# Attention phases of a three-layer transformer kernel: order of transposes and values, and banks of the scores

## The edit

Three things change. The scores of the heads lie in banks 2, 3 and 5 in turn (`n % 3`), not in 2, 3, 5 and 7, and the scores of a pair wait until VectorE has read the head two before the pair's first one (the first head of the pair before), not the last head of the pair before that. The six transposes of a pair stand together, ahead of the values, the first head's in bank 4 and the second's in bank 7. So the values of step m stand directly ahead of the scores of step m+1. ScalarE's copies follow the same order.

```diff
--- before.py
+++ after.py
@@ -489,7 +489,7 @@
 
         def score_bank(n):
 
-            return ((2, 3), (5, 7))[n // 2 % 2][n % 2]
+            return (2, 3, 5)[n % 3]
 
         def exp_count(n):
             return 2 * n + 2 + min(max(n - 15, 0), 8)
@@ -885,8 +885,8 @@
             def scores(pair):
 
                 n0 = pair[0].n
-                if n0 >= 4:
-                    pe.wait_ge(s_logit, 2 * n0 - 4)
+                if n0 >= 2:
+                    pe.wait_ge(s_logit, 2 * n0 - 2)
                 if pair[0].kind == "swa" and pair[0].i == 0:
                     pe.wait_ge(s_rope, 5)
                 if pair[0].kind == "dsa":
@@ -907,12 +907,10 @@
                                             start=False, stop=bool(lo))
                         ins.then_inc(s_score, 1)
 
-            def transposes(a, b=4):
+            def transposes(a, b):
                 pe.wait_ge(s_prob, 2 * a.n + 2)
-                if b == 6 and a.n >= 2:
-                    pe.wait_ge(s_o, a.n // 2)
-                if b == 4 and a.n >= 1:
-                    pe.wait_ge(s_pt, a.n)
+                if a.n >= 2:
+                    pe.wait_ge(s_pt, a.n - 1)
                 for j in range(3):
                     last = pe.transpose(banks[:, b, j * P:(j + 1) * P], logit[:, a.n % KEPT, j * P:(j + 1) * P], ident)
                 last.then_inc(s_tr, 1)
@@ -946,11 +944,10 @@
                     for step in between.get(2 * m, []) + between.get(2 * m + 1, []):
                         step()
                     if 1 <= m <= len(pairs):
-                        transposes(pairs[m - 1][0])
+                        transposes(pairs[m - 1][0], 4)
+                        transposes(pairs[m - 1][1], 7)
                     if m >= 2:
                         values(pairs[m - 2])
-                    if 1 <= m <= len(pairs):
-                        transposes(pairs[m - 1][1], 6 if m == 1 else 4)
                 after()
 
             def out_open():
@@ -1569,7 +1566,7 @@
 
             def attend(heads, between):
 
-                def transposed(a, b=4):
+                def transposed(a, b):
                     act.wait_ge(s_tr, a.n + 1)
                     act.activation(logit[:, a.n % KEPT, :], banks[:, b, 0:TRI], ACT.Copy).then_inc(s_pt, 1)
 
@@ -1581,14 +1578,13 @@
                     for step in between.get(2 * m, []) + between.get(2 * m + 1, []):
                         step()
                     if 1 <= m <= len(pairs):
-                        transposed(pairs[m - 1][0])
+                        transposed(pairs[m - 1][0], 4)
+                        transposed(pairs[m - 1][1], 7)
                     if m >= 2:
                         a = pairs[m - 2][1]
                         at = (a.n // 2 % 2) * T
                         act.wait_ge(s_pv, a.n + 1)
                         act.activation(a.out, banks[:, 6, at:at + T], ACT.Copy).then_inc(s_o, 1)
-                    if 1 <= m <= len(pairs):
-                        transposed(pairs[m - 1][1], 6 if m == 1 else 4)
 
             def ffn(name, conv):
                 u0 = U[name]
```

## The program it belongs to

```python
s = jnp.einsum('bqhd,bkhd->bhqk', qi, k, preferred_element_type=jnp.float32) * scale
s = s + ci[..., :, None] - cum[..., None, :]
s = jnp.where(kpos[None, :] <= qpos[:, None], s, -jnp.inf)
p = jax.nn.softmax(s, axis=-1)
return jnp.einsum('bhqk,bkhd->bqhd', p.astype(v.dtype), v)
```

## Where the time went without the edit

| what | value |
|---|---|
| time, median of 3 runs | 1247.74 us (1246.8 to 1252.13) |
| time of the profiled execution | 1252.38 us |
| its span | 1250.8 us |
| TensorE (PE) busy | 1226.8 us, 98% |
| VectorE (DVE) busy | 822.0 us, 66% |
| ScalarE (ACT) busy | 286.7 us, 23% |
| chain that ended last: PE, DMA, DVE, ACT | 92%, 3%, 2%, 2% |
| the attention's transposes (L917), 120 of them | 273 ns in the median; PE idle before them 2.7 us 16 times ("issue"), 1.5 us 4 times (DVE L1929) |
| the attention's values (L933), 80 | 404 ns; PE idle before them 3.5 us 19 times ("issue") |
| the attention's scores (L899), 160 | 374 ns; PE idle before them 5.1 us 14 times ("issue"), 1.7 us once (DVE L1952), 0.8 us 3 times (DVE L1917) |

### One profiled run, no edit

One profiled execution on the slowest core, in us unless ns is written; L12 is line 12 of the kernel. 1 busy time (PEld: TensorE's weight loads), 2 busy tenths in 40 slices (PEclk: granted clock), 3 DMA queues, 4 the chain that ended last, 5 costly groups with the idle time before them and its releaser, 6 DMA issues.

```text
span 1250.8 us, 28608 instructions
## 1 busy us (share of the span) xinstructions
PE 1226.8 (98%) x11372; PEld 977.0 (78%) x11372; DVE 822.0 (66%) x1863; ACT 286.7 (23%) x756; POOL 78.0 (6%) x135
## 2 busy tenths in 40 slices
PE   7999999999999999999999999999999999999997
PEld 3688888999999867789999998887656876556654
DVE  6365564888888645646677676975547568556765
ACT  4232303112111413640000004466300000000002
POOL 0010000000000010000000000100010000000030
PEclk9999999999999999999999999999999999999999
DMA  9999984577777583045777786598599999999993
GB/s 352 413 399 415 352 300 136 180 273 272 267 273 271 213 309 126 23 169 183 285 255 265 273 307 231 200 417 225 193 394 411 413 408 408 408 421 406 409 406 132
DMA packets 74183, 368.79 MB, mean 295 GB/s; under 512 B 8355, under 2 KB 8611, under 8 KB 49338
## 3 DMA queue, kind: packets, MB, share of 16 engines
q1 hardware_dynamic: 56594, 271.22, 57.4%
q0 software_dynamic: 17520, 96.64, 20.1%
HBM read 347.76 MB, written 20.06 MB: 294 GB/s over the span
## 4 chain that ended last, share of the span: by engine, by line
PE 92%; DMA 3%; DVE 2%; ACT 2%; issue 1%; DVEq 0%; SPq 0%; POOLq 0%; POOL 0%; ACTq 0%
PE banks L1007 21%; PE banks L737 19%; PE banks L994 12%; PE banks L1439 9%; PE banks L1331 9%; PE banks L1414 4%; PE banks L1075 2%; PE banks L762 2%; PE banks L856 2%; PE banks L816 2%; PE banks L1321 2%; PE banks L899 1%; DMA side<-ada 1%; PE banks L917 1%; PE banks L933 1%
## 5 line engine op out<-in xcount | busy, mean ns | idle before, releaser
L1876 DVE CUSTOM_DVE_ANT_0 side<-side 128x1024 f32<-128x1024 f32 x128 | 151.1, 1220 | 34.4 <-DMA side<-ada 34.3
L737 PE MATMUL banks<-h,ring 128*128 128x256 f32 x768 | 171.0, 381 | 0.0
L737 PEld LDWEIGHTS banks<-h,ring 128*128 128x128 f32 x768 | 145.1, 190 | 23.4 <-issue 4.3
L994 PE MATMUL banks<-arena,ring 128*128 128x256 f32 x704 | 160.2, 381 | 0.0
L994 PEld LDWEIGHTS banks<-arena,ring 128*128 128x128 f32 x704 | 130.5, 191 | 16.9 <-issue 1.4
L1331 PE MATMUL banks<-ring,arena 128*32 128x256 f32 (+1 forms) x1064 | 89.6, 469 | 0.8 <-ACT arena L1783 0.8
L737 PE MATMUL banks<-arena,ring 128*128 128x256 f32 x384 | 84.6, 381 | 0.8 <-DVE arena L2170 0.6
L1007 PEld LDWEIGHTS banks<-h,ring 128*128 128x128 f32 x672 | 81.5, 192 | 2.0
L1007 PE MATMUL banks<-arena 128*128 128x128 f32 x672 | 81.9, 276 | 0.0
L737 PEld LDWEIGHTS banks<-arena,ring 128*128 128x128 f32 x384 | 72.6, 190 | 12.0 <-DVE x L1971 1.0
L1007 PE MATMUL banks<-arena,ring 128*128 128x128 f32 x672 | 81.9, 275 | 0.0
(11 more groups left out here) (378 smaller groups left out, 1769.5 us busy)
## 6 DMA issues: line engine op xcount, KB each, us to landing
ring<-stream SPq DMA_DIRECT2D x247, 512.0 KB, 5.5
ring<-experts SPq DMA_DIRECT2D x96, 1024.0 KB, 16.7
side<-ada POOLq DMA_DIRECT2D x64, 1024.0 KB, 7.6
side<-experts SPq DMA_DIRECT2D x24, 1024.0 KB, 18.5
arena<-experts SPq DMA_DIRECT2D x8, 1024.0 KB, 19.3
yrows<-side POOLq DMA_DIRECT2D x1, 6144.0 KB
hrows<-side POOLq DMA_DIRECT2D x1, 5632.0 KB
arena<-lasts SPq DMA_DIRECT2D x8, 512.0 KB, 19.6
```

The source lines that it names most:

```text
L737: last = pe.matmul(bank(u, a, a + T), ring[:, s, (k0 + kc) * P:(k0 + kc + 1) * P], moving[:, kc, :], start=(kc == 0), stop=(kc == kn - 1))
L994: last = pe.matmul(banks[:, 4 + c // 2, (c % 2) * T:(c % 2 + 1) * T], ring[:, s, c * P:(c + 1) * P], hid[:, j % 2, :], start=False, stop=F ...
L1876: dve.tensor_tensor_reduce(weights, weights, cond[:, 0 if layer0 else 1, :], 1.0, 0.0, ALU.mult, ALU.add, accum_out=msum[:, n:n + 1]).then ...
```

## Measured

Slower: a run takes 1.4% more time than it did.

| kernel | median of 4 runs | lowest to highest |
|---|---|---|
| before, timed beside it | 1248.97 us | 1246.8 to 1252.13 us |
| changed | 1267.89 us | 1263.98 to 1269.38 us |

The ratio is 1.0144, with a 95% interval of 1.0128 to 1.016. The spans of the two profiled executions are 1250.8 and 1267.5 us, 16.7 us apart.

A forecast was written before the change was run, and what follows sets the result against it. The prediction took TensorE to bound the kernel (busy 98% of the span). Its terms, 6.0 + 2.1 + 1.4 + 1.5 - 1.5 = 9.5 us of added time, led to 1257 us, range 1252.5 to 1261.5 us.

The forecast's parts named there:

- The repeated steps: Pairs 5 to 7 of the second attention, 4 to 7 of the third: scores start 0.85 us later each, 6.0 us.
- The first attention: Scores at 99.45 and 114.97 us would wait for VectorE's reads, which are late because of dot products; together 2.1 us.
- The ends of the second and third attention: Steps with no scores left wait for the second head's softmax ahead of the values: 0.7 us in each of two attentions.
- the early scores of the second and third another 1.5 us or so: Early scores of the second and third attention: claimed to cost another 1.5 us or so.
- switches saved elsewhere give back 1.5 us: Switches between matmul shapes saved on TensorE elsewhere: claimed to give back 1.5 us.
- a switch between matmul shapes: One of two 0.17 us idle times on TensorE per step removed, in 17 steps: 2.9 us saved at most.
- The prediction's way to the other side: In the attentions, VectorE's reads seldom hold the scores and only the switches count: 1245 us.

## Review

### Why the prediction was wrong

The direction was right, the size was not: 1257 us was predicted, at most 1261.5 us, and 1267.89 us was measured. In the attentions the change cost 17.8 us: 7.4 at the start of the third, 5.6 in seven repeated steps, 2.1 in waits of the first, 1.7 at the ends of the second and third, and 1.0 in the early part of the second.

**The main cause of the outcome: with three banks the scores wait for VectorE's read of a head scored just before.** With the banks cut to three and nothing else changed, the kernel took 1263.5 us against 1251.23 us: 12 us, two thirds of the loss; TensorE waited 11.2 us for that read. In the full change it waited 14.5 us. The other third of the loss came with the new order, which moved the start of that read back by 0.34 us in each repeated step (4.93 us with three banks alone, 5.27 us in the full change) and made the ends of two attentions longer, and with 1.5 us of clock that varied between executions.

**The repeated steps were sized rightly.** The prediction added 0.85 us for each of seven steps, 6.0 us, because the values now stand directly ahead of the scores, release VectorE, and VectorE must read a head before the scores may start. The trace shows 0.96 us of idle time in a step of the second attention, which grew from 4.39 to 5.27 us; three such steps together lost 2.56 us and four in the third attention 3.05 us, 5.6 us in all. When the third attention was given eight rows for the softmax, so that VectorE need not wait for the values, the step fell to 4.24 us. The Trainium skill, in Perfetto Trace Analysis, section Optimization Strategy, says that a gap repeated on the engine that should be saturated can mean too little SBUF or PSUM for the next tile. By that rule, the trace agrees: with six rows and four banks the gap was not there, with six rows and three banks it was, and with eight rows and three banks it was gone.

**The first attention was sized rightly too,** 2.1 us predicted and 2.23 us measured, though the waits stood elsewhere. The prediction took the wait of the third and fourth pair; in fact the second pair's wait of 1.59 us came first and left 0 and 0.17 us for those. The sum held because the fourth pair's scores cannot start before VectorE's read, 33.15 us behind the first scores in place of 31.05 us; that the second pair would wait was not seen.

**The ends of the second and third attention cost a little more than predicted,** 0.95 and 0.74 us where 0.7 us each was estimated for the steps with no scores left, in which the second head's transposes now wait ahead of the values.

**The step that failed: the price of the early scores, "the early scores of the second and third another 1.5 us or so".** Measured: 7.35 us at the start of the third attention and 0.97 us in the early part of the second, 8.3 us. Two things were missed in it.

- The second pair of every attention. Before, an attention's first four heads went to four banks, and the second pair's scores waited for no read of this attention. With three banks its second head needs the bank of the very first one. At the start of the third attention VectorE still had a rotary embedding in front of its first read, of the result of matmuls that ended just ahead of the scores. That read began 3.3 us behind the first scores, and the second pair's scores began 4.0 us behind them. The prediction names no wait of a second pair. With four banks for the first two pairs the 12.63 us from the first to the third pair's scores went back to 5.29 us.
- The clock. After that idle time the granted clock was 0.57 over the next 7.4 us, and 16 matmuls took 5.89 us in place of 3.56 us. With 7 matmuls of unused output in the idle time, and the scores starting as late as ever, the clock stayed at 1.00 and the attention was 3.0 us shorter. The prediction priced waits as idle time alone. The Trainium skill, in TensorE: Matmul & The Clock Gate, section What's actually happening, says that "the default state is throttled, and activity releases the throttle". By that rule the trace agrees: 3.1 us without work was followed by 1.2 GHz, 3.1 us of filler was not.

**A second term failed: "switches saved elsewhere give back 1.5 us".** Nothing came back. The prediction counted a switch between matmul shapes, 0.17 us of idle time, as saved in 17 steps. It is saved only where scores follow the values, in 4 steps each of the second and third attention, and 7 of these 8 are the repeated steps, priced with it already; in the eighth it is lost in a wait of 2.29 us. Where other matmuls follow the values, the 0.17 us only moves from behind the values to ahead of those matmuls. In the second attention of the kernel before, the transposes behind the values start after 0.17 us of idle time (521.73 us) and the output projection behind them after none (522.01 us); in the changed kernel the projection itself, now behind the values, starts after 0.17 us (527.76 us). In the first attention the three such steps went from 15.42, 3.34 and 2.56 us to 15.47, 3.38 and 2.61 us. What the saving is worth shows with eight rows for the softmax in the third attention: 4.24 us for a step in place of 4.38 us, so at 8 steps an estimated 1.1 us in the whole kernel.

The prediction's way to the other side, that the reads seldom hold the scores (1245 us), did not come: they held 13 of the 20 pairs' scores.

### What to carry to other kernels

Before a buffer is taken from a ring, write down for every use, the first ones of each phase above all, what releases the buffer it now needs and what stands in front of that release on the other engine; the steady state is not the worst place. Two rings in a cycle (here banks and softmax rows) can be harmless while one of them has room to spare, and a chain when both are tight: values, VectorE's start, VectorE's read, next scores. Price a wait on TensorE with the clock behind it, and read the granted clock in the windows after every new gap.

### What the hardware showed that was not expected

- The length of the idle time alone did not decide whether the clock fell. Ahead of the fifth pair's scores in the second attention TensorE was idle for 2.28 or 2.29 us in the changed kernel and in four variants of it; the granted clock then fell to 0.50 or 0.51 behind it in two of the five (the changed kernel and that with 7 matmuls of unused output in the third attention) and the same eight matmuls took 1.65 us, and 0.93 us in the other three. With the kernel before and only its banks cut to three, they took 0.93 us behind 2.13 us of idle time. In the kernel before, 1.67 us of idle time at that place were enough, with 0.50 from 502.4 to 505.0 us. So 1.5 us between two profiled executions is this alone: the second attention took 69.74 or 68.20 us with the same instructions. What decides it, the runs do not show.
- A matmul of 128x128 by 128x256 in f32 is recorded twice, 0.22 us each: 14 calls gave 28 records and took 6.2 us.
- Delays overlap: with four banks for the first two pairs, and so without the second pair's wait in the first attention (1.59 us), the fourth pair's grew from 0.17 to 1.90 us, the clock fell behind it, and the attention became 1.5 us longer with one wait fewer.
